# A 2 MB place for the odd expert's first gate half, the scatter between gate and up products, one PLE projection piece in the routing

## What was changed

1. **The odd expert's first gate half has a place of its own.** Four tiles of 1024 columns (`odd_rows`): a new tile `odd0`, and three stretches that are free in the expert loop (one of them constants that only the mixers read, for which the constants are put in another order, one the tokens `p` that the routing transposes). The half is loaded by four DMAs of 512 KB, in which a partition gets one row of 4 KB. Expert 1's are issued in the routing, behind the first expert's down halves (three, and the fourth after the `p` transposes). From then on slot 0 serves the even experts alone: behind expert `e + 1`'s down halves SP issues expert `e + 2`'s first gate half into slot 0, and behind expert `e + 2`'s down halves the four pieces of expert `e + 3`'s.
2. **The scatter of the pair before stands between the gate and the up products** of the even expert, not behind the gather; DVE adds its four pieces between the clips of gate and up.
3. **One of the six pieces of the PLE projection is computed in the routing**, right behind the transposes of `p`; ACT evacuates it behind the exponential of the routing. The other five stay in the middle of the loop. `wpj` is loaded ahead of the first expert's gate halves.

```diff
-        att = sb("att", [P, 1664])
+        att = sb("att", [P, 1536])
+        odd0 = sb("odd0", [P, D])
...
+        odd_rows = (odd0[:, :], zz(D, D), c("tloc", D), zz(5632, D))
...
-        PJ_BANK = [6, 7, 3]
+        PJ_BANK = [3, 6, 7]
...  # SP
             sp.wait_ge(up_done, 2 * KD)
+            sp.wait_ge(stored_pool, 16 * 9)
+            sp.dma_start(wpj, rows256("w_ple_proj", 0)).then_inc(ple_full, 16)
             for s in (0, 2):
                 load_first(s)
...
             for s in (8, 10):
                 load_first(s)
-            sp.wait_ge(stored_pool, 16 * 9)
-            sp.dma_start(wpj, rows256("w_ple_proj", 0)).then_inc(ple_full, 16)
...
-            def load_pass(e, n):
-                for s in range(0, RING, 2):
+            def load_pass(e, n, first=0, ahead=0):
+                for s in range(first, RING, 2):
                     wait_read(sp, s, n)
...
-            with sp.Fori(1, NE) as p:
-                load_pass(p, p)
+            def load_odd(e, rows_, ahead=0):
+                for i in rows_:
+                    sp.dma_start(odd_rows[i], half_of(e, 0, ahead)[:, i]).then_inc(slot_full[1], 16)
+            load_odd(1, (0, 1, 2))
+            sp.wait_ge(pTt_done, 2)
+            load_odd(1, (3,))
+            with sp.Fori(0, NE - 3, 2) as e:
+                load_pass(e, e + 1, 2, 1)
+                wait_read(sp, 0, e + 1)
+                sp.dma_start(w4(0), half_of(e, 0, 2)).then_inc(slot_full[0], 16)
+                load_pass(e, e + 2, 2, 2)
+                wait_read(sp, 0, e + 2)
+                load_odd(e, range(4), 3)
+            load_pass(NE - 1, NE - 1, 2)
...  # ACT, in the routing, behind the exponential
+            pj_evac(0)
...  # ACT, in the middle of the loop
-            for n in range(6):
+            for n in range(1, 6):
...  # DVE, in swiglu, behind the clip of the gate
+                if pair_before is not None:
+                    accumulate(pair_before, range(4))
...
-                swiglu(e0)
+                swiglu(e0, p)
                 hot(e0 + 1)
-                accumulate(p)
+                accumulate(p, (4,))
...  # PE, in the routing, behind the transposes of p
+            pe.wait_ge(ple_full, 48)
+            ple_proj(0)
...  # PE, in project
-                    if k % 4 == 0:
+                    if odd and k == 0:
+                        pe.wait_ge(slot_full[1], n * 32 + 16 * USED0[1] + 32)
+                    elif k == 0 and s0 == 0:
+                        pe.wait_ge(slot_full[0], filled * 16 + 16 * (USED0[0] + 1))
+                    elif k % 4 == 0:
...
-                                   w3(s, 2, D)[:, k % 2, 512 * hf:512 * hf + 512], ...
+                                   (odd_rows[k] if odd and k < 4 else w3(s, 2, D)[:, k % 2])[:, 512 * hf:512 * hf + 512],
...  # PE, in gate_up
                 project(n, 0, xsT, bank[0], g_done, True, filled)
+                if pair_before is not None:
+                    scatter(pair_before, pair_before * 4 + 1)
                 project(n, 4, xsT, bank[1], u_done, True)
...  # PE, in pair
-                gate_up(e0, e0 + 1)
+                gate_up(e0, e0 + 1, p, p)
                 gather(p + 1, 1)
-                scatter(p, p * 4 + 1)
                 hidden_T(e0)
```

More of the change, by code:

```diff
@@ L45 @@
 _at = 0
-for _name, _n in (("ident", P), ("ones", P), ("triu", P), ("slot", SLOTS), ("tloc", NT), ("amask", 448),
-                  ("seqm", NB), ("half", 2), ("par", 2), ("npar", 2), ("imask", NI), ("start", NT),
-                  ("sel", H * P), ("hot", NE + 2), ("pidx", 1), ("halfpi", 1)):
+for _name, _n in (("ident", P), ("ones", P), ("triu", P), ("slot", SLOTS), ("hot", NE + 2), ("pidx", 1), ("halfpi", 1),
+                  ("tloc", NT), ("amask", 448), ("seqm", NB), ("half", 2), ("par", 2), ("npar", 2), ("imask", NI),
+                  ("start", NT), ("sel", H * P)):
     CONST[_name] = (_at, _at + _n)
@@ L83, in c @@
             a, b = CONST[name]
-            return cst[:, a:b]
+            return cst[:, a:a + n if n else b]
         def Z(n, m=1):
@@ L167, in hybrid_step @@
         btab = zz(ZU * NT, D)[0:2 * NE, :]
+        odd_rows = (odd0[:, :], zz(D, D), c("tloc", D), zz(5632, D))
         yb = att[:, 512:1536]
         wr_sb = zz(ZQ * NT + D, 256)
-        mg, ms, mu = (zz(6400 + 512 * n, 512) for n in range(3))
-        m0_ = 28 * NT
+        mg, ms, mu = (zz(6656 + 512 * n, 512) for n in range(3))
+        m0_ = 28 * NT + 256
         sel = zz(m0_, 384).rearrange("p (t a s) -> p t a s", t=TT, a=2)
@@ L694, in _, with pj_evac @@
                 a(pT[:, k, :], bank[k][:, 0:NT], ACT.Copy).then_inc(pT_ready, 1)
+            def pj_evac(n):
+                w = TW[n // 2]
+                act.wait_ge(pj_done, n + 1)
+                a(pproj[n // 2][0:w, (n % 2) * 512:(n % 2) * 512 + 512], bank[PJ_BANK[n % 3]][0:w, :], ACT.Copy).then_inc(pj_ready, 1)
             act.wait_ge(rl_ready, 1)
             a(exw.rearrange("p t e -> p (t e)"), exw.rearrange("p t e -> p (t e)"), ACT.Exp).then_inc(rl_ready, 1)
+            pj_evac(0)
             act.wait_ge(xn_ready, 2 * TT)
@@ L729, in _ @@
                 pair_act(p)
-            for n in range(6):
-                w = TW[n // 2]
-                act.wait_ge(pj_done, n + 1)
-                a(pproj[n // 2][0:w, (n % 2) * 512:(n % 2) * 512 + 512], bank[PJ_BANK[n % 3]][0:w, :], ACT.Copy).then_inc(pj_ready, 1)
+            for n in range(1, 6):
+                pj_evac(n)
             with act.Fori(MID, NR) as p:
@@ L1191, in swiglu, with accumulate @@
                 V.tensor_tensor(hb, mu, ms, ALU.mult).then_inc(hb_ready, 1)
-            def accumulate(n):
-                for m in range(5):
+            def accumulate(n, units=range(5)):
+                for m in units:
                     tt, hf = m // 2, m % 2
@@ L1571, in _, with ple_proj, ple_rest @@
                 last.then_inc(pTt_done, 1)
-            def ple_proj():
-                pe.wait_ge(ple_full, 48)
+            def ple_proj(n):
+                tt, hf = n // 2, n % 2
+                w = TW[tt]
+                for k in range(2):
+                    if n == 0:
+                        pe.wait_ge(pT_ready, k + 1)
+                    last = mm_(bank[PJ_BANK[n % 3]][0:w, :], pT[:, k, tt * P:tt * P + w], wpj[:, k, 512 * hf:512 * hf + 512], start=k == 0, stop=k == 1)
+                last.then_inc(pj_done, 1)
+            pe.wait_ge(ple_full, 48)
+            ple_proj(0)
+            def ple_rest():
                 pe.wait_ge(acc_add, 2 + 5 * MID)
[L1576 to L1579, removed]
+                for n in range(1, 6):
+                    if n >= 4:
                         pe.wait_ge(pj_ready, n - 2)
-                    for k in range(2):
-                        last = mm_(bank[PJ_BANK[n % 3]][0:w, :], pT[:, k, tt * P:tt * P + w], wpj[:, k, 512 * hf:512 * hf + 512], start=k == 0, stop=k == 1)
-                    last.then_inc(pj_done, 1)
+                    ple_proj(n)
                 pe.wait_ge(pj_ready, 6)
@@ L1621, in _, with project @@
             pe.wait_ge(bt_full, 48)
-            pe.wait_ge(pT_ready, 2)
-            def project(n, s0, srcT, dst, done, biased):
+            pe.wait_ge(pj_ready, 1)
+            def project(n, s0, srcT, dst, done, biased, filled=None):
+                odd = filled is None and s0 == 0
                 for k in range(KD):
                     s = s0 + k // 2
-                    if k % 4 == 0:
+                    if odd and k == 0:
[3 more added lines that the diff above has]
+                    elif k % 4 == 0:
                         pe.wait_ge(slot_full[s], n * 16 + 16 * (USED0[s] + 1))
@@ L1631, in project @@
                         last = mm_(dst[64 * hf:64 * hf + 64, :], srcT[:, (k % 4) * P + 64 * (k // 4):(k % 4) * P + 64 * (k // 4) + 64],
-                                   w3(s, 2, D)[:, k % 2, 512 * hf:512 * hf + 512], start=not biased and k == 0, stop=k == KD - 1)
+                                   (odd_rows[k] if odd and k < 4 else w3(s, 2, D)[:, k % 2])[:, 512 * hf:512 * hf + 512],
+                                   start=not biased and k == 0, stop=k == KD - 1)
                     if k % 4 == 3:
@@ L1687, in _ @@
                 pair(p)
-            ple_proj()
+            ple_rest()
             with pe.Fori(MID, NR) as p:
@@ L1698, in _ @@
                     gather_T(q + (NE + 1))
-                    gate_up(q + NE, q + (NE + 2))
+                    gate_up(q + NE, q + (NE + 2), q + NR)
                     weights_T(q + (NR + 1))
```

14 lines of the change are left out of this document (8 added, 6 removed).

## The computation

```python
hn = rmsnorm(h, g_mix); z = hn @ w_in            # splits: ssm, q, k, v, o, gates
h = h + merged(s5(z), mlstm(z)) @ w_out          # the "mixers"
x = rmsnorm(h, g_ffn)
top_val, top_idx = top_k(x @ w_router + b_router, 4)     # 4 of 32 experts per token
for e in experts:                                # w_gate[e], w_up[e], w_down[e]: 1024 x 1024
    g = minimum(x @ w_gate[e] + b_gate[e], 7)
    u = clip(x @ w_up[e] + b_up[e], -7, 7)
    out += weight_of_token * ((g * sigmoid(1.702 * g) * (u + 1)) @ w_down[e] + b_down[e])
h = h + out
h = h + sigmoid(rmsnorm(h, g_ple) @ w_ple_gate) * (p @ w_ple_proj)    # PLE, p: 256 wide
y = rmsnorm(h, g_final)
```

## Where the time went without the edit

| | |
|---|---|
| median of 3 runs | 1328.12 us |
| profiled execution | 1328.18 us, of which its span is 1326.3 us |
| PE busy | 1279.6 us (96%) |
| DVE, ACT, POOL busy | 414.8, 245.6, 35.0 us |
| DMA over the span | 448.36 MB, mean 338 GB/s |
| stages | mixers to about 300, routing to 341, expert loop to 1268, end to 1326 us |

### One profiled run, no edit

How to read it: one execution, slowest core, us unless ns; L and a number is a source line. 1 busy time by engine, 2 the same in 40 slices (tenths; PEclk the granted TensorE clock), 3 DMA queues, 4 the chain that set the end, 5 groups by cost and what they waited for, 6 DMA issues and landing times.

```text
span 1326.3 us, 14254 instructions
## 1 busy us (share of the span) xinstructions
PE 1279.6 (96%) x5761; PEld 550.7 (42%) x5761; DVE 414.8 (31%) x675; ACT 245.6 (19%) x437; POOL 35.0 (3%) x52
## 2 busy tenths in 40 slices
PE   6999999999999999999999999999999999999986
PEld 5666667755333333333333333333333333333342
DVE  5589944424312122221212121221212212121324
ACT  4455341102111101111010111101011010100033
POOL 3011210010000000000000000000000000000000
PEclk9999999999899999999999999999999999999998
DMA  9333253194699999999999999999999999999931
GB/s 288 124 99 124 70 152 133 34 347 166 258 400 429 428 427 429 429 429 428 427 429 429 428 428 427 428 428 428 429 428 428 427 430 429 427 428 427 430 147 40
DMA packets 61835, 448.36 MB, mean 338 GB/s; under 512 B 5036, under 2 KB 32528, under 8 KB 36976
## 3 DMA queue, kind: packets, MB, share of 16 engines
q1 hardware_dynamic: 60992, 446.84, 82.1%
q0 software_dynamic: 816, 1.15, 0.4%
HBM read 444.13 MB, written 3.84 MB: 338 GB/s over the span
## 4 chain that ended last, share of the span: by engine, by line
PE 77%; DMA 13%; DVE 8%; issue 1%; ACT 1%; DVEq 0%; ACTq 0%; SPq 0%
PE bank L1631 41%; DMA ring<-in_w_up 13%; PE bank L1310 7%; PE bank L1599 5%; PE bank L1642 5%; PE bank L1540 3%; PE bank L1424 2%; PE bank L1719 2%; PE bank L1656 2%; PE bank L1647 1%; PE bank L1606 1%; PE bank L1663 1%; PE bank L1288 1%; PE bank L1582 1%; PE bank L1444 1%
## 5 line engine op out<-in xcount | busy, mean ns | idle before, releaser
L1631 PE MATMUL bank<-ring,hnT 128*64 128x512 f32 x3072 | 675.1, 594 | 11.0 <-DMA ring<-in_w_up 11.0
L1631 PEld LDWEIGHTS bank<-ring,hnT 128*64 128x64 f32 x3072 | 215.1, 137 | 454.7 <-issue 431.0
L1310 PE MATMUL bank<-hnT,ring 128*128 128x320 f32 x576 | 168.5, 443 | 1.2 <-DVE hnT L798 1.2
L1184 DVE TENSOR_SCALAR zT<-bank 128x512 f32<-128x512 f32 x32 | 22.1, 692 | 430.4 <-PE bank L1631 430.4
L1310 PEld LDWEIGHTS bank<-hnT,ring 128*128 128x128 f32 x576 | 107.3, 193 | 46.3 <-issue 5.9
L1599 PE MATMUL bank<-xkv,zT 128*64 128x512 f32 x396 | 93.2, 607 | 0.0
L1186 DVE TENSOR_SCALAR zT<-bank 128x512 f32<-128x512 f32 x32 | 22.1, 692 | 211.3 <-PE bank L1631 211.3
L718 ACT ACTIVATE att<-bank 64x512 f32<-64x512 f32 x64 | 37.9, 592 | 245.5 <-PE bank L1631 244.7
L1198 DVE TENSOR_TENSOR zT<-zT,bank 128x512 f32<-128x512 f32 x85 | 58.5, 688 | 63.0 <-PE bank L1642 42.2
L689 ACT ACTIVATE hnT<-bank 128x512 f32<-128x512 f32 x33 | 19.7, 597 | 279.0 <-PE bank L1599 279.0
L1642 PE MATMUL bank<-att,zT 128*128 128x512 f32 x136 | 66.1, 618 | 1.3 <-ACT att L718 1.3
(11 more groups left out here) (379 smaller groups left out, 834.5 us busy)
## 6 DMA issues: line engine op xcount, KB each, us to landing
ring<-in_w_up SPq DMA_DIRECT2D x64, 2048.0 KB, 22.5
ring<-in_w_gate SPq DMA_DIRECT2D x64, 2048.0 KB, 19.5
ring<-in_w_down SPq DMA_DIRECT2D x64, 2048.0 KB, 18.7
ring<-in_w_in SPq DMA_DIRECT2D x18, 1024.0 KB, 5.8
ring<-in_w_out SPq DMA_DIRECT2D x4, 1024.0 KB, 9.6
ring<-in_w_ple_gate SPq DMA_DIRECT2D x2, 2048.0 KB, 21.2
ring<-in_w_ssm_up SPq DMA_DIRECT2D x2, 1024.0 KB, 4.8
ring<-in_state_ml_c SPq DMA_DIRECT2D x4, 512.0 KB, 6.0
```

Of the source, the lines that this page charges most:

```text
L1184: V.tensor_scalar(mg, bank[0][:, :], LIMIT, None, ALU.min).then_inc(g_ready, 1)
L1310: last = mm_(bank[z_bank(n)][:, 0:NT], wz[:, k, half * P:half * P + P], hn3[:, k, :], start=k == 0, stop=k == KD - 1)
L1631: last = mm_(dst[64 * hf:64 * hf + 64, :], srcT[:, (k % 4) * P + 64 * (k // 4):(k % 4) * P + 64 * (k // 4) + 64], w3(s, 2, D)[:, k % 2, 51 ...
```

## A guess before measuring

The load stream, DMA at 428 GB/s, was taken to bound the expert loop. The terms -2.7 + 0.3 + 3.2 - 0.9 = -0.1 us, against the profiled 1328.18 us, gave 1328.1 us; range 1322.8 to 1333.2 us.

## On the chip

About level: a run takes 0.19% more time than it did.

The changed kernel takes 1330.38 us (median of 20 runs, 1327.65 to 1333.04); beside it the kernel before takes 1327.24 (20 runs). The ratio is 1.0019, 95% interval 1.0013 to 1.0026, so the change costs 2.5 us (1.7 to 3.5); the two medians are 3.1 us apart. That lies inside the range, and under the 0.3% that I called "same", but it is a slowdown that so many runs can tell from nothing, where the forecast was no change (-0.1 us). The profiled execution took 1330.41 us, its span 1328.6, against 1326.3 before.

What follows compares the result with a forecast made beforehand.

Steps and rivals of the forecast that it cites:

- same: Whole kernel: a change of less than 0.3%, 4.0 us, either way; chance 0.67.
- clock, part 3: Routing: the PLE piece keeps PE's clock up, or back up, for the gather, which ends earlier; -2.7 us.
- scatter, pair 1: First pair: the moved scatter leaves less cover behind the up products and delays issuing expert 1's down halves; +0.3 us.
- rows of 4 KB, part 1: Expert loop: 15 odd experts' halves load at 410 GB/s, 0.21 us more each; +3.2 us.
- scatter, last pair: Last pair: PE's last wait moves to the odd expert's second up half, and PE closes in to that landing; -0.9 us.
- Rival 1: Routing: the clock stays down in the gather; +1.2 instead of -2.7 us, 1332.0 us; chance 0.22.
- Rival 2: Load stream: the 2 MB lead reaches the end; another -4.9 us, 1323.2 us; chance 0.09.
- Rivals 3 and 4: In the load queue each further DMA costs 0.33 us, +15 us, chance 0.11; or restarts the stream, +90 us, chance 0.01.

Runs made afterwards that it cites:

- part1_place: The kernel before with only the odd expert's first gate half in four pieces in its own place, and its order of loads; 1330.8 us, +0.30%.
- part3_dense: The kernel before with one PLE piece in the routing, `wpj` loaded earlier, and two further 512-column products whose results nobody reads; 1327.07 us, 0.9993.
- rows4: The kernel before with every half of experts 1 to 31 loaded by two DMAs of 1 MB in runs of 4 KB; 1371.93 us, 1.0331.
- reorder_oldscatter: The changed kernel with slot 0's half and the odd pieces issued ahead of the down halves, and the scatter back behind the gather; 1328.85 us, 1.0007.
- reorder: The changed kernel with slot 0's half and the odd expert's four pieces issued ahead of the down halves; 1330.65 us, 1.0017.
- part2_scatter: The kernel before with only the scatter of the pair before moved between the gate and up products; 1327.54 us, 1.0007.

## Review

### Why the prediction was wrong, step by step

The time was 2.3 us off (1328.1 against 1330.38), and the sign was lost with it: the sum was a gain and a price that cancelled, and the gain did not come.

| term | forecast | measured |
|---|---|---|
| clock, part 3 | -2.7 | -1.2 in these two profiles, -0.5 on average |
| scatter, pair 1 | +0.3 | +0.6 |
| rows of 4 KB, part 1 | +3.2 | +3.4 (loop of part1_place) |
| scatter, last pair | -0.9 | -0.9 to -0.6 (the loop changes by -0.3 to 0, with the +0.6 in it) |
| sum | -0.1 | +2.2 in the profiles, +2.5 in the times |

**The step that failed** is part 3's "With products of 512 columns in the gap I expect the clock to stay up, or to be back when the gather starts", worth -2.7 us. Its chain held as far as the loop: with the clock up, part3_dense takes 2.8 us less from mask to bias than before (2.3 less than the average of the six kernels without the piece, below), and 0.26 more ahead of the mask. What failed is the premise that the piece alone would do it. It ran at 1.00; behind it come rank products of few columns and 1.19 us of waiting for DVE's ranks, and the clock falls there, 5 us later than before (11.4 us behind the start of the logits, where before has 7.5) and straight onto the gather. Rival 1 had the low gather right, and its price wrong: the piece itself ran at 1.00 and delayed nothing. The term was also read from a single profile whose gather was the slowest of all: 5.39 us, where six kernels without the piece take 4.50 to 5.39, 4.85 on average, and six with it (and without the dense products) 4.19 to 4.49, 4.36 on average. From mask to bias that is 9.82 against 9.33 us. A clock that falls at another time in each execution has to be taken from several, or with a range.

**Part 1 was right in mechanism and size.** The 2 MB went into the idle time ahead of 346 us; from 346 to 370 us DMA then moved 2.2 MB less, 5.2 us at 428 GB/s, where some 5 were forecast; the lead was lost at SP's wait for slot 8, and 15 halves paid for their rows; the window of w_out in which nothing but rows of 4 KB moves gave 410 GB/s, and the loop of *rows4* gives 410 again. Rival 2 did not happen; *reorder_oldscatter* shows that its lead was there for another order of issues, about half of it, and *reorder* that the new scatter spends it. Rivals 3 and 4 are excluded: at most 0.07 us for one more issue in the queue, where they needed 0.33 and 2.0 (and the third decides from 0.09). With them falls, for pieces in a full queue, the time that I estimated by the Trainium skill's fixed cost for each DMA ("DMA: Bandwidth & Descriptors", section "Anatomy of one DMA").

**Part 2.** In pair 1, from the first gate product to the first down product takes 364.70 - 341.92 = 22.78 us after, and 363.99 - 341.85 = 22.14 before: +0.6, not +0.3. Of this, 0.3 lie between `hidden_T` and `gather_T`, as forecast (363.12 - 362.35 = 0.77 against 0.47); the rest stands in the stretch ahead of `hidden_T` (362.35 - 341.92 = 20.43 against 20.18 us) and behind `gather_T`, for which the forecast had nothing. In the last pair the mechanism was right: the last wait moved to the odd expert's second up half, as said (up to 1256.94 us). Forecast for it were 1252.8 us by the stream of before; with the rows' 3.4 us and the 0.7 us by which the down halves of expert 1 are issued later (368.34 against 367.63) that is 1256.9. So PE did close in to that landing, but the landing came later by what pair 1 had cost. part2_scatter shows it without the rows: its loop is 0.3 us shorter, although expert 1's first down half is issued 0.65 us later, counted from the first bias product (368.99 - 341.54 = 27.45 against 26.80 us). The two terms together came to -0.3 to 0 instead of -0.6, and the term whose size was wrong is pair 1's, +0.6 instead of +0.3.

**The form of the forecast.** Two terms of about 3 us each, with opposite signs, made -0.1. The likelier statement was "between 0 and +3.2": the price had a window of this trace behind it, the gain a premise that no row showed.

### What to carry to other kernels

Where a full DMA queue bounds a loop, keep the longest runs you have: a buffer that is cut into single rows pays in every pass for a lead that is gained once. So use such a place once, where the queue is idle, and go back to long runs; expect little of it all the same, here 0.6 us of the loop in one profile. A lead counts only if the next thing in the order of issues can go ahead too, and nothing else of the same expert is pushed behind it.

### What the runs showed of the hardware

Run length matters well above a kilobyte, with the queue full: 428 GB/s for runs of 16 KB, 422 for 8 KB, 410 for 4 KB. The Trainium skill has a load stream with rows of 4 KiB at 408.7 GB/s ("DMA: Bandwidth & Descriptors", section "iDMA fabric — 4 AXI ports for 8 engines, asymmetric across TPBs"), with which *rows4* agrees; its section "Specifications" asks for no more than 512 B for line rate, and by that the three should not differ: from 4 to 16 KB the rate still rises by 4%.

Behind a loop and a skipped branch PE can stand idle with no tile or semaphore to wait for that the profile shows: 2.4 to 3.0 us ahead of the transposes in every kernel whose pair stands in the loop alone, none in the three in which one more copy of it is written out. In the eleven a transfer of instructions starts only when PE has come to the end of what it had to do, in the three some 6 us before PE needs it. Those 2.4 us, with slower transposes behind them where the clock fell, were worth as much as the whole change cost, and the profile of before had shown them as idle time put down to "issue".
